# Hybrid decoder layer: the decay path in two bf16 parts, row maxima in PSUM, and the mixers' order and banks laid out anew

**Profile.** One profiled execution on the slowest core, in us unless ns is written; L12 is line 12 of the kernel. 1 busy time (PEld: TensorE's weight loads), 2 busy tenths in 40 slices (PEclk: granted clock), 3 DMA queues, 4 the chain that ended last, 5 costly groups with the idle time before them and its releaser, 6 DMA issues.

```text
span 2547.8 us, 50953 instructions; the slowest of 8 cores (2536.7 to 2547.8 us)
## 1 busy us (share of the span) xinstructions
PE 2376.6 (93%) x14486; PEld 1168.5 (46%) x14486; DVE 1909.0 (75%) x3850; ACT 1534.2 (60%) x3287; POOL 1124.0 (44%) x1538
## 2 busy tenths in 40 slices
PE   2888889999999999999999998899999999999998
PEld 1333444444544544544454454444444444444443
DVE  3576767777777777777777777778787878788786
ACT  1666556666666666666666666455464646455562
POOL 2222053443443444444344343455555554655554
PEclk9799999999999999999999998999999999999999
DMA  9997132534521221210000006431112120211111
GB/s 166 183 186 145 42 92 41 80 54 66 80 43 34 51 51 26 51 43 26 26 34 34 18 34 195 140 107 59 59 44 73 34 75 31 78 34 67 45 40 50
DMA packets 75826, 174.38 MB, mean 68 GB/s; under 512 B 7497, under 2 KB 44873, under 8 KB 74866
## 3 DMA queue, kind: packets, MB, share of 16 engines
q1 hardware_dynamic: 48562, 128.10, 15.4%
q0 software_dynamic: 26992, 43.03, 13.4%
HBM read 180.03 MB, written 51.40 MB: 91 GB/s over the span
## 4 chain that ended last, share of the span: by engine, by line
PE 66%; DVE 16%; issue 8%; ACT 5%; DMA 3%; DVEq 1%; POOL 1%; another core or an unknown queue 0%; ACTq 0%; POOLq 0%; SPq 0%
PE bank L1016 22%; PE bank L822 14%; PE bank L1028 11%; PE bank L976 4%; DVE stats L1453 3%; DVE negm L1600 2%; DVE mrow L1594 2%; DVE bank L1589 2%; DMA w_ga<-w_ada 2%; DVE PTp L1682 1%; PE bank L843 1%; ACT P L1049 1%; ACT hp L1049 1%; DVE U L1624 1%; PE bank L745 1%
## 5 line engine op out<-in xcount | busy, mean ns | idle before, releaser
L1016 PE MATMUL bank<-h2T,w_up 128*128 128x512 bf16 x2816 | 612.6, 380 | 3.8 <-DVE acc L1792 2.0
L1016 PEld LDWEIGHTS bank<-h2T,w_up 128*128 128x128 bf16 x2816 | 275.0, 98 | 337.9 <-issue 9.2
L1028 PE MATMUL bank<-w_down_sb,fbuf 128*128 128x512 bf16 x1408 | 307.6, 379 | 0.1
L1049 ACT ACTIVATE acc<-bank,cb,cw 128x512 f32<-128x512 f32 x352 | 273.1, 779 | 41.5 <-POOL fbuf L2034 40.1
L1792 DVE SCALAR_TENSOR_TENSOR acc<-bank,cw,acc 128x510 f32<-128x510 f32 x352 | 263.5, 749 | 37.4 <-DVE acc L1789 0.9
L1789 DVE SCALAR_TENSOR_TENSOR acc<-bank,cw,acc 128x511 f32<-128x511 f32 x352 | 261.2, 742 | 29.4 <-ACT acc L1049 22.6
L2034 POOL TENSOR_TENSOR fbuf<-acc,acc 128x512 bf16<-128x512 f32 x176 | 224.1, 1273 | 24.4 <-ACT acc L1049 20.6
L1028 PEld LDWEIGHTS bank<-w_down_sb,fbuf 128*128 128x128 bf16 x1408 | 136.9, 98 | 161.5 <-issue 0.6
L1892 POOL TENSOR_TENSOR rn<-mv,small 128x1 f32<-128x1 f32 x162 | 36.9, 228 | 370.4 <-DVE mv L1460 369.9
L1049 ACT ACTIVATE halo<-bank 128x2 f32<-128x2 f32 x352 | 60.1, 171 | 198.9 <-PE bank L1016 197.6
L2045 POOL TENSOR_TENSOR acc<-acc,edge 128x2 f32<-128x2 f32 x352 | 69.9, 199 | 242.0 <-DVE acc L1792 214.7
(11 more groups left out here) (254 smaller groups left out, 5029.9 us busy)
## 6 DMA issues: line engine op xcount, KB each, us to landing
xr<-x_main SPq DMA_DIRECT2D x33, 512.0 KB, 4.7
s_x<-xr SPq DMA_DIRECT2D x33, 512.0 KB, 4.6
xa<-s_x SPq DMA_DIRECT2D x33, 512.0 KB, 3.9
xb<-s_x SPq DMA_DIRECT2D x32, 512.0 KB, 3.6
xr<-x_pre SPq DMA_DIRECT2D x31, 512.0 KB, 8.4
out<-xb SPq DMA_DIRECT2D x30, 512.0 KB, 2.7
s_up<-w_up POOLq DMA_DIRECT2D x8, 1408.0 KB, 18.7
w_up<-s_up SPq DMA_DIRECT2D x11, 1024.0 KB, 13.7
```

Of the source, the lines that this page charges most:

```text
L1016: m = te.matmul(bk[:, :], lhsT=w_up[c // 4][:, kc, (c % 4) * 128:(c % 4 + 1) * 128], rhs=h2T[:, kc, :], start=(kc == 0), stop=(kc == KC - 1))
L1028: m = te.matmul(bk[:, :], lhsT=fbuf[:, kk, s * 128:(s + 1) * 128], rhs=w_down[:, kk, half * 512:(half + 1) * 512], start=(kk == 0), stop=( ...
L1049: ac.activation(out=out, in_=in_, func=func, **kw).then_inc(s.sem, s.up(*event))
```

**Old kernel.**

| What | Value |
|---|---|
| Median time of three | 2559.9 us (2544.12 to 2794.17) |
| Span of the profiled execution, slowest core | 2547.8 us (cores: 2536.7 to 2547.8) |
| Busy over the span | TensorE 2376.6 us (93%), VectorE 1909.0 (75%), ScalarE 1534.2 (60%), GpSimd 1124.0 (44%) |
| Mean granted TensorE clock of that core | 0.981 |
| Chain that ended last, by engine | TensorE 66%, VectorE 16%, issue 8%, ScalarE 5%, DMA 3% |
| One mixer step | 37.46 us (the transposes of q, L957, start in the chain at 800.69, 838.17 and 875.63 us) |
| A 128x512 bf16 product, feed-forward part (L1016) | 612.6 us busy over 2816: 0.217 us apiece |
| Eight bf16 transposes in the chain (L813) | 0.45 us |

**Task.**

```python
h = layer_norm(x) * (1.0 + scale1) + shift1
proj = h @ w_in[l]
qa, ka, va, ra, lra, qb, kb, vb, gates = jnp.split(proj, SPLIT_POINTS, axis=-1)   # lra has 16 columns
log_a = jax.nn.log_sigmoid((lra @ gla_w_lr[l] + gla_b_lr[l]).astype(jnp.float32)) / GLA_TAU
# gla_chunked, chunks of 64
gcum = jnp.cumsum(gc.astype(jnp.float32), axis=3)
q_mid = qc * jnp.exp(gcum - g_mid)
k_mid = kc * jnp.exp(g_mid - gcum)
# swa_with_sinks, 16 heads, window 128
s = jnp.where(mask[None, None, None], s, -jnp.inf)
m = jnp.maximum(jnp.max(s, -1, keepdims=True), sink)
p = jnp.exp(s - m)
p = p / (jnp.sum(p, -1, keepdims=True) + jnp.exp(sink - m))
```

**Modification.** The cut of the diff shows the arithmetic, the banks and the order lists. The projection of the 16 low-rank columns moves into the kv product; its result is split into a bf16 high part and a bf16 remainder and transposed once, and z becomes one bf16 product over 128 rows that holds the products of the parts. The log-sigmoid result is split likewise (zh by ScalarE, zl by GpSimd), so D and the chunk sums become pairs of bf16 products that add up in PSUM. The scratch tile of the log-sigmoid becomes E1. Row maxima are written into the half of a score bank that the merge by mask has freed. Both merges of a unit now come before both maxima. The turn to the feed-forward part has the same order as before.

```diff
-PE_STEP = [("lra", "s", 0), ("sc", "t", 0), ("kqT", "t", 0), ("wo", "w", 0), ("A", "t", 0), ("kv", "s", 0), ("wo", "w", 1), ("sc", "t", 1), ("v", "s", 0),
-           ("z", "s", 0), ("U", "t", 0), ("v", "s", 1), ("sc", "t", 2), ("qb", "s", 0), ("qb", "s", 1), ("pt", "t", 0), ("o", "t", 0), ("sc", "t", 3),
-           ("D", "s", 0), ("q", "s", 0), ("r", "s", 0), ("k", "s", 0), ("pt", "t", 1), ("pv", "t", 0), ("r", "s", 1), ("pv", "t", 1), ("swaT", "s", 0),
-           ("ga", "s", 0), ("xT", "n", 0), ("gb", "s", 0), ("ga", "s", 1), ("y", "t", 0), ("gb", "s", 1)]
+PE_STEP = [("kv", "s", 0), ("sc", "t", 0), ("kqT", "t", 0), ("lra", "s", 0), ("wo", "w", 0), ("z", "s", 0), ("A", "t", 0), ("wo", "w", 1),
+           ("sc", "t", 1), ("U", "t", 0), ("v", "s", 0), ("v", "s", 1), ("sc", "t", 2), ("qb", "s", 0), ("qb", "s", 1), ("pt", "t", 0),
+           ("sc", "t", 3), ("o", "t", 0), ("D", "s", 0), ("q", "s", 0), ("k", "s", 0), ("r", "s", 0), ("pv", "t", 0), ("pt", "t", 1), ("r", "s", 1),
+           ("pv", "t", 1), ("swaT", "s", 0), ("ga", "s", 0), ("gb", "s", 0), ("xT", "n", 0), ("ga", "s", 1), ("y", "t", 0), ("gb", "s", 1)]
...
-DVE_STEP = [("ga", "t", 1), ("sc", "t", 0), ("wo", "w", 0), ("A", "t", 0), ("kv", "s", 0), ("wo", "w", 1), ("sc", "t", 1), ("U", "t", 0), ("ln1", "w", 0),
-            ("sc", "t", 2), ("z", "s", 0), ("ln", "n", 0), ("pt", "t", 0), ("qb", "s", 0), ("qb", "s", 1), ("sc", "t", 3), ("D", "s", 0), ("o", "t", 0),
-            ("q", "s", 0), ("k", "s", 0), ("pt", "t", 1), ("pv", "t", 0), ("pv", "t", 1), ("xT", "n", 0)]
-POOL_STEP = [("kv", "s", 0), ("ga", "t", 1), ("ln1", "w", 0), ("ln", "n", 0), ("qb", "s", 1), ("D", "s", 0), ("y", "t", 0)]
+DVE_STEP = [("kv", "s", 0), ("sc", "t", 0), ("ga", "t", 1), ("A", "t", 0), ("wo", "w", 0), ("wo", "w", 1), ("sc", "t", 1), ("U", "t", 0),
+            ("z", "s", 0), ("ln1", "w", 0), ("sc", "t", 2), ("qb", "s", 0), ("ln", "n", 0), ("pt", "t", 0), ("sc", "t", 3), ("qb", "s", 1),
+            ("D", "s", 0), ("q", "s", 0), ("o", "t", 0), ("k", "s", 0), ("pt", "t", 1), ("pv", "t", 0), ("pv", "t", 1), ("xT", "n", 0)]
+POOL_STEP = [("kv", "s", 0), ("ga", "t", 1), ("zl", "s", 0), ("ln1", "w", 0), ("qb", "s", 1), ("ln", "n", 0), ("D", "s", 0), ("y", "t", 0)]
+BANK = {"kv": 7, "lra": 0, "z": 0, "Lc": 0, "pt0": 0, "pt1": 5, "kT": 0, "kqT": 6, "A": 7, "U": 4, "o": 6, "sc0": 4, "sc1": 6, "sc2": 4,
+        "sc3": 4, "pv0": 0, "pv1": 5, "pv2": 7, "qT": 6, "y": 4, "xT": 6}
...
             def lra(s, a):
-                bk = take(0, ("lra", s), a_lra, s)
+                bkb = take(BANK["lra"], ("lra", s), a_lra, s)[:, :].bitcast(BF16)
+                te.wait_ge(v_lo.sem, v_lo.of(s))
+                done(te.transpose(bkb[:, 0:128], lra4[:, :, :].rearrange("p g c -> p (g c)"), ident_bf[:, :]), p_mix, "lra", s)
...
-                for kc in range(KC):
-                    m = te.matmul(bk[0:16, 0:128], lhsT=w_sm[:, kc, 0:16], rhs=hTs[s % 2][:, kc, :], start=(kc == 0), stop=(kc == KC - 1))
-                done(m, p_mix, "lra", s)
-
-            def kv(s, a):
-                proj(("kv", s), s, w_sm[:, :, 16:272], v_ropek, s, ring=0)
+                proj(("kv", s), s, w_sm[:, :, :], v_ropek, s, ring=BANK["kv"])
...
-                done(te.matmul(bk[:, :], lhsT=lraT[:, :], rhs=w_lr[:, :], start=True, stop=True), p_mix, "z", s)
+                done(te.matmul(bk[:, :], lhsT=lraT[:, :], rhs=w_lr4[:, :], start=True, stop=True), p_mix, "z", s)
...
-                te.wait_ge(v_ls.sem, v_ls.of(s))
-                done(te.matmul(bk[:, :], lhsT=tri, rhs=zt[:, :], start=True, stop=True), p_mix, "D", s, 0)
-                bk = take(0, ("Lc", s), v_ein, s)
+                te.wait_ge(a_zh.sem, a_zh.of(s))
+                te.matmul(bk[:, :], lhsT=tri[:, :], rhs=zh[:, :], start=True, stop=False)
+                te.wait_ge(g_zl.sem, g_zl.of(s))
+                done(te.matmul(bk[:, :], lhsT=tri[:, :], rhs=zl[:, :], start=False, stop=True), p_mix, "D", s, 0)
+                bk = take(BANK["Lc"], ("Lc", s), v_ein, s)
                 for h in range(4):
-                    m = te.matmul(bk[:, 2 * h:2 * h + 2], lhsT=zt[:, h * 128:(h + 1) * 128], rhs=selc, start=True, stop=True)
+                    te.matmul(bk[:, 2 * h:2 * h + 2], lhsT=zh[:, h * 128:(h + 1) * 128], rhs=selc[:, :], start=True, stop=False)
+                    m = te.matmul(bk[:, 2 * h:2 * h + 2], lhsT=zl[:, h * 128:(h + 1) * 128], rhs=selc[:, :], start=False, stop=True)
...
+            def zh_(s, a):
+                after(v_ls, s)
...
+                act(zh[:, :], E1[:, :], AF.Copy, a_zh, s)
...
+                rowmax = views[1][:, 0, 1 - cs, 0:4].rearrange("p (g i) -> p g i", g=2)
                 for g in range(2):
...
-                    done(ve.tensor_reduce(out=mrow[:, 8 * g + 2 * u:8 * g + 2 * u + 2], in_=cur, axis=mybir.AxisListType.X, op=ALU.max), v_cp, t, u, g, "m")
+                    done(ve.tensor_reduce(out=rowmax[:, g, :], in_=views[g][:, :, cs, :], axis=mybir.AxisListType.X, op=ALU.max), v_cp, t, u, g, "m")
...
-                done(ve.scalar_tensor_tensor(out=heads(negm), in0=heads(mrow), scalar=-SSCALE, in1=heads(nsink), op0=ALU.mult, op1=ALU.min), v_m, t, u)
+                done(ve.scalar_tensor_tensor(out=heads(negm), in0=rowmax, scalar=-SSCALE, in1=heads(nsink), op0=ALU.mult, op1=ALU.min), v_m, t, u)
...
+            def zl_(s, a):
+                after(a_zh, s)
+                if s:
+                    after(p_mix, "D", s - 1, 1)
+                done(po.tensor_tensor(out=zl[:, :], in0=E1[:, :], in1=zh[:, :], op=ALU.subtract), g_zl, s)
```

More of the change, by code:

```diff
@@ L268, in build @@
         creg = Region(nc, c_start, ident_at)
-        w_lr = creg.put("w_lr_sb", [17, 512])
+        w_lr4 = creg.put("w_lr4", [128, 512], BF16)
+        lra4 = creg.put("lra4", [128, 4, 32], BF16)
+        lraT = creg.put("lraT", [128, 128], BF16)
+        creg.at = c_start + 2048
         cosT = creg.put("cosT", [128, NSUB + 1, 8])
         sinT = creg.put("sinT", [128, NSUB + 1, 8])
-        cst = creg.put("cst", [128, 266])
+        cst = creg.put("cst", [128, 138])
+        tri = creg.put("tri", [128, 128], BF16)
+        selc = creg.put("selc", [128, 2], BF16)
         mcur_bf = creg.put("mcur_bf", [128, 128], BF16)
@@ L307, in build @@
         r2 = Region(nc, p2_at, c_start)
-        zt = r2.put("zt", [128, 512])
+        zh = r2.put("zh", [128, 512], BF16)
+        zl = r2.put("zl", [128, 512], BF16)
         qtm_at = r2.at
@@ L440, in build @@
             (PE_STEP, PE_JOIN), (ACT_STEP, ACT_JOIN), (DVE_STEP, DVE_JOIN), (POOL_STEP, POOL_JOIN)))
-        PE_MIX, ACT_MIX, DVE_MIX, POOL_MIX = PE_MIX + PE_TURN + FFN, ACT_MIX + ACT_TURN + FFN, DVE_MIX + DVE_TURN + FFN, POOL_MIX + POOL_TURN + FFN
+        PE_MIX, ACT_MIX, DVE_MIX, POOL_MIX = (mix + turn + FFN for mix, turn in (
+            (PE_MIX, PE_TURN), (ACT_MIX, ACT_TURN), (DVE_MIX, DVE_TURN), (POOL_MIX, POOL_TURN)))
         norms = [("p",) + (g * 4 + s,) for name, g, s in DVE_RUN if name == "ln"] + [("ln", 0)] + [(name, i) for name, i, a in DVE_MIX if name in ("ln", "ln1")]
@@ L472, in build @@
         p_pre, p_mix, p_ffn = sig("p_pre"), sig("p_mix"), sig("p_ffn")
-        a_silc, a_trig, a_xn, a_hTp, a_lraP, a_z, a_w, a_kTM, a_GT, a_U, a_hT, a_lra, a_v, a_kv, a_qtm, a_kqT, a_P, a_es, a_E, a_e, a_sq, \
+        a_silc, a_trig, a_xn, a_hTp, a_lraP, a_z, a_zh, a_w, a_kTM, a_GT, a_U, a_hT, a_lra, a_v, a_kv, a_qtm, a_kqT, a_P, a_es, a_E, a_e, a_sq, \
             a_rms, a_qT, a_kT, a_sil, a_RA, a_SB, a_yT, a_h2T, a_halo, a_acc, a_gelu, a_norm = (
-            sig("a_" + n) for n in ("silc", "trig", "xn", "hTp", "lraP", "z", "w", "kTM", "GT", "U", "hT", "lra", "v", "kv", "qtm", "kqT", "P",
+            sig("a_" + n) for n in ("silc", "trig", "xn", "hTp", "lraP", "z", "zh", "w", "kTM", "GT", "U", "hT", "lra", "v", "kv", "qtm", "kqT", "P",
                 "es", "E", "e", "sq", "rms", "qT", "kT", "sil", "RA", "SB", "yT", "h2T", "halo", "acc", "gelu", "norm"))
-        v_c, v_sc, v_ang, v_row, v_one, v_stat, v_hTp, v_ls, v_scan, v_tot, v_kout, v_s0, v_G, v_Gb, v_GT, v_hT, v_ropek, v_ropeq, v_cp, v_m, v_AT, v_U, \
+        v_c, v_sc, v_lo, v_ang, v_row, v_one, v_stat, v_hTp, v_ls, v_scan, v_tot, v_kout, v_s0, v_G, v_Gb, v_GT, v_hT, v_ropek, v_ropeq, v_cp, v_m, v_AT, v_U, \
             v_ein, v_qm, v_km, v_PT, v_den, v_tb, v_tb2, v_ya, v_RA, v_x, v_h2T, v_halo, v_edge, v_acc, v_dn, v_cen, v_aff = (
-            sig("v_" + n) for n in ("c", "sc", "ang", "row", "one", "stat", "hTp", "ls", "scan", "tot", "kout", "s0", "G", "Gb", "GT", "hT", "ropek", "ropeq",
+            sig("v_" + n) for n in ("c", "sc", "lo", "ang", "row", "one", "stat", "hTp", "ls", "scan", "tot", "kout", "s0", "G", "Gb", "GT", "hT", "ropek", "ropeq",
                 "cp", "m", "AT", "U", "ein", "qm", "km", "PT", "den", "tb", "tb2", "ya", "RA", "x", "h2T", "halo", "edge", "acc", "dn", "cen", "aff"))
-        g_init, g_rstd, g_wo, g_ktm, g_qtm, g_T, g_RA, g_y, g_aff, g_init3, g_edge, g_f, g_out = (
```

(80 more changed lines are left out.)

91 lines of the change are left out of this document (53 added, 38 removed).

**Predicted.** TensorE was taken to bound the 33 mixer steps: 86 us off for its lighter products, 10 off for the row maxima, 10 back for new waits, so 86 less and 2474 us; range 2448 to 2512 us in 8 of 10 cases.

**Outcome.** Change in run time: +2.2%.

The changed kernel takes 2603.9 us (median of 4 runs), the kernel before 2552.7 in the same comparison: 1.0215 times as long, 95% interval 1.0183 to 1.0247. So it is slower, by about 2%; the interval reaches to both sides of 2%. The ratio is that of three runs of each (2602.8, 2603.2 and 2604.7 us; 2544.1, 2545.5 and 2559.9) and stands for some 55 us, the two medians for 51. The profiled execution took 2603.15 us and its slowest core spans 2601.6; before, 2547.8. The forecast was 2474 us.

A forecast was written before the change was run, and what follows sets the result against it.

The forecast's parts named there:

- the prediction's term for new waits: Across the mixer steps: new waits between engines should give back some 10 us of the gain.
- The slow case that it named: TensorE waits for the decay chain before D: 4 us a step lost against 2.6 saved, about 2605 us; no separate chance.
- What leaves TensorE leaves the step: In the 33 mixer steps, TensorE is the limit: 3.82 us out, 1.21 in, 2.6 us a step, 86 us in all.
- D and the chunk sums: On TensorE, per step: 1.12 and 0.97 us leave; bf16 products of 0.43 and about 0.45 us replace them.
- The low-rank projection: On TensorE, per step: 0.61 us leaves, and one transpose of 0.06 us comes in.
- Sixteen more columns in kv: On TensorE, in the kv product: they add 0.05 us a step.
- The row maxima in PSUM: In VectorE's chain: the fourth negm no longer waits out GpSimd's add; up to 1.6 us leaves, 0.3 a step counted.
- a gain of 10 us from TensorE's wait ahead of the transposes of P: TensorE's 0.85 us idle there shrinks as negm stops waiting: 0.3 us a step counted, or 10 us.
- The load on VectorE: In the mixer steps: VectorE has room but rises to about 80% of a 34.6 us step.

**Why the prediction was wrong.**

The change replaced float32 products of the decay path on TensorE by bf16 ones, kept the row maxima of the scores in PSUM, and laid out the order of all engines anew. The forecast was 2474 us against 2560, a gain; measured were 2603.9 against 2552.7, so 51 us slower. Its base of 2560 us also lay 14 us above the two fastest runs of the kernel before (2544.1 and 2545.5).

**The main cause: VectorE's second rotary unit of the window queries now stands behind the last scores unit, and TensorE waits for the PSUM bank it reads.** The large products share three banks in turn, and the product three places behind that of the second half of the queries, k, needs its bank. VectorE now first does the merges and maxima of the last scores (1.6 us), negm (the negated row maxima that the exponentials need), and a 16-wide sum for the sinks, esum, that stands 2.15 us until GpSimd's add ends, and only then the rotary products. TensorE waited 2.1 to 2.5 us ahead of k in 30 of 31 steps, and in 13 of them the granted clock fell to its lower level, 1.2 GHz, behind the wait (0.72 over the 6 us from 896), which cost some 1.7 us more. Three runs show it, each by the slowest of the same four cores, on which the kernel before took 2545.0 us; the changed kernel as it is spanned 2601 to 2603 us in its own comparison. With those two units of VectorE in their old order alone, the changed kernel took 2546.3 us, and the loss was gone. With the order kept and only the 16-wide sum put behind the rotary unit, it took 2531.2: k then started 2.03 us behind q instead of 4.33. With the two units swapped in the kernel before, and nothing else, that kernel became 102 us slower (2646.8), with a wait of 2.37 us at the product that takes the bank there. So the delay is made of two parts: a wait on GpSimd, which the kernel before had too (in negm, 1.77 us), and a unit behind it that TensorE needs, which the change brought. The step that failed is the prediction's term for new waits: it counted 10 us in all, where the one wait ahead of k is 74.0 us by the page. It read the diff for its arithmetic and did not follow who frees which bank in the new lists. The slow case that it named was a wait of TensorE for the decay chain ahead of the cumulative sum D; TensorE did not wait there in the steady steps.

**"What leaves TensorE leaves the step" was right in direction and twice too large.** The forecast took 3.82 us of busy time out and put 1.21 in, 2.6 a step. Read as the distance from the start of one product to the start of what follows, the low-rank projection, kv, z, and D with the chunk sums took 4.28 us before (0.55 + 0.87 + 1.06 + 1.80) and 2.94 after (0.80 + 1.02 + 0.21 + 0.91): about 1.3 saved. The terms that were mis-sized:
- D and the chunk sums took 1.80 us in the queue before, not 1.12 + 0.97 = 2.09, since the busy time of one piece overlaps that of the next; after, 0.91, close to the forecast's 0.88.
- The low-rank projection was to fall from 0.61 to 0.06 us. Its transpose depends on a subtraction by VectorE of what kv has just produced, and TensorE stands 0.40 us for it. With that wait the piece takes 0.80 us of the queue in its quickest steps and 0.83 in the median one, where the projection took 0.55: it costs more than what it replaced.
- Sixteen more columns in kv were counted at 0.05 us and took 0.15.

**Of the 1.3 us, about 0.9 showed in an order without the long wait.** With the new arithmetic, and the back half of the step in the order and banks of the kernel before, the kernel took 2523.9 us beside 2545.0 on the same four cores, steps of 36.6 us where there were 37.46. New waits of TensorE took the rest. With this order, and GpSimd's two wide operations of the first layer norm's scale and shift cut to one column, TensorE's busy time was 2.1 us a step shorter than in the kernel before with the same cut, and the step 1.0 shorter. In 1000 us it waited 14.6 us for the bank of the chunk sums, 11.5 for the low-rank parts and 6.8 for the bank of U, none of which the kernel before does. No run removed one of these waits alone, so what each costs in time is not shown.

**The row maxima in PSUM did what the forecast said to negm, and little for the step.** Its 1.77 us fell to 0.16. But the 16-wide sum behind it reads two SBUF tiles as negm used to, and it took over the wait: 0.18 us before, 2.15 after. The forecast counted a gain of 10 us from TensorE's wait ahead of the transposes of P (the exponentials). In 1000 us of mixer steps these waits were 21.6 us before and 18.1 with the new arithmetic and the old back half. No run changed the place of the maxima alone. The Trainium skill, page "SBUF — State Buffer", section "SBUF: two separate sides", has a shared port pair that a VectorE operation with two SBUF inputs and a GpSimd operation hold one at a time; the trace agrees: negm with one input in PSUM never waited (165 ns at most, also in the 30 steps of the run with the old back half in which a wide GpSimd operation was at work), esum with two in SBUF took 2.15 us, and with GpSimd's wide operations cut to one column it took 0.175. In the kernel before, the same cut gave 22 us (2525.6 beside 2548.0). The wait's own share of that is not shown, as the cut also takes some 4.1 us of busy time a step off GpSimd.

**The load on VectorE did not make the loss.** It was busy for 75% of the span before and 73% after, and putting two of its units back in their old order, at the same amount of work, took the whole loss back.

What stays open: the first step's transposes of the window queries start 4.2 us later than before, that step is 6.6 us longer, and the part behind the last step is 6.7 us longer. In the first step GpSimd scales w_o before it does the norm for the next sub-tile, and TensorE waits 9.66 us ahead of that sub-tile's transposes; with the old back half, which has GpSimd's norm earlier among other things, the first step took 38.7 us instead of 48.65. None of these was tried alone.

**What to carry to other kernels.**

When a change reorders engines, list for each PSUM bank of a ring who frees it and what stands ahead of that reader on its engine, before counting what the arithmetic saves: here one exchange of two units on an engine that is busy for 75% of the time cost over 100 us. Take the price of a short product from the starts of neighbours in the queue, not from busy time, and add the hand-over from another engine where its input is fresh. When an operation's wait on another engine is removed, look at the operation behind it: here negm's operand went to PSUM, and the wait of about 2 us went to the 16-wide sum, which still read two SBUF tiles.

**What the runs showed that was not expected.**

- A repeated wait of 2.44 us was followed by a stretch at the lower clock in 13 of 31 steps and not in the other 18. In the kernel before with the two units of VectorE swapped, the wait of 2.37 us was followed by such a stretch 29 times in 31 (0.95 to 0.97 over the windows of 100 us from 900 to 1200), and one group of eight products took 3.28 us instead of 1.89. So the length of the wait alone does not decide it, and what does is not shown. Where the clock fell, a wait of 2.44 us cost about 4.1. With waits of 1.28 us a step, in the changed kernel with the two units in their old order, the clock stayed at 1.00 from 900 to 1200 us. The Trainium skill, page "TensorE: Matmul & The Clock Gate", section "A second HAM failure mode: psum-queue depth-cycling", tells of a kernel whose TensorE idles briefly between groups of products over PSUM banks and goes back and forth between the two clock levels; the trace agrees, with 0.72 in one stretch of 6 us behind such a wait and 1.00 in another.
- Eight bf16 products of two columns took 0.20 us in a row (890.71 to 890.91), where the eight float32 instructions took 0.84 (902.53 to 903.37): 25 ns apiece.
- The exchange of two units cost the kernel before more (102 us) than it cost the changed kernel (about 55 us, 2601 to 2603 beside 2546.3). In the kernel before, the clock fell behind 29 waits and not 13; in the changed kernel, taking the wait away from k let another of 1.28 us appear at the first product with P.
